# Latent keys turned by VectorE in blocks and carried by ScalarE, with all engine loops written out

**Profile.** One profiled execution on the slowest core, in us unless ns is written; L12 is line 12 of the kernel. 1 busy time (PEld: TensorE's weight loads), 2 busy tenths in 40 slices (PEclk: granted clock), 3 DMA queues, 4 the chain that ended last, 5 costly groups with the idle time before them and its releaser, 6 DMA issues.

```text
span 1402.2 us, 20187 instructions
## 1 busy us (share of the span) xinstructions
PE 1395.2 (99%) x6648; PEld 1169.4 (83%) x6648; DVE 1046.5 (75%) x1969; ACT 706.6 (50%) x1032; POOL 102.5 (7%) x67
## 2 busy tenths in 40 slices
PE   9999999999999999999999999999999999999999
PEld 6888888888888888888888888888888888888887
DVE  6767767747667868877877877887887788789653
ACT  6555555646544544544544454544454445454442
POOL 0101001000010001000101100101010110010000
PEclk9999999999999999999999999999999999999999
DMA  9653544455556545645654654565556456555544
GB/s 355 232 173 125 166 143 142 147 190 179 183 187 203 191 151 180 205 155 180 182 194 149 197 181 163 183 198 167 166 188 189 159 186 194 160 181 190 171 165 150
DMA packets 71233, 252.49 MB, mean 180 GB/s; under 512 B 7904, under 2 KB 8288, under 8 KB 71136
## 3 DMA queue, kind: packets, MB, share of 16 engines
q1 hardware_dynamic: 70704, 249.95, 54.7%
q10 hardware_dynamic: 432, 1.31, 0.3%
HBM read 249.14 MB, written 2.10 MB: 179 GB/s over the span
## 4 chain that ended last, share of the span: by engine, by line
PE 94%; DVE 2%; issue 2%; ACT 1%; DMA 0%; POOL 0%; SPq 0%; DVEq 0%; POOLq 0%
PE acc L1271 85%; PE turn L1303 1%; PE score L1514 1%; PE pv_bank L1536 1%; PE score L1519 1%; PE pv_bank L1540 1%; DVE qT L1180 1%; PE pv_bank L1315 1%; PE score L1411 1%; PE score L1413 1%; DVE w_lo L794 1%; PE turn L1397 0%; DMA raw<-in_w_in 0%; PE og_bank L1323 0%; POOL rms L426 0%
## 5 line engine op out<-in xcount | busy, mean ns | idle before, releaser
L794 DVE TENSOR_TENSOR w_lo<-raw,w_hi 128x1024 fp32r<-128x1024 f32 x463 | 574.2, 1251 | 205.9 <-ACT w_hi L478 196.9
L478 ACT ACTIVATE w_hi<-raw 128x1024 fp32r<-128x1024 f32 x463 | 482.4, 1050 | 397.2 <-PE acc L1271 386.0
L1271 PE MATMUL acc<-w_hi,xa_hi 128*128 128x512 f32 x956 | 378.7, 396 | 0.6 <-DVE w_lo L794 0.4
L1271 PE MATMUL acc<-w_hi,xa_lo 128*128 128x512 f32 x956 | 372.8, 390 | 0.0
L1271 PE MATMUL acc<-w_lo,xa_hi 128*128 128x512 f32 x956 | 372.2, 389 | 0.0
L1271 PE MATMUL acc<-w_hi,xb_hi 128*128 128x512 f32 (+1 forms) x640 | 249.4, 390 | 0.0
L1271 PE MATMUL acc<-w_hi,xb_lo 128*128 128x512 f32 (+1 forms) x640 | 245.9, 384 | 0.0
L1271 PE MATMUL acc<-w_lo,xb_hi 128*128 128x512 f32 (+1 forms) x640 | 245.5, 384 | 0.0
L1271 PEld LDWEIGHTS acc<-w_hi,xa_lo 128*128 128x128 f32 x956 | 179.4, 188 | 37.9
L1271 PEld LDWEIGHTS acc<-w_hi,xa_hi 128*128 128x128 f32 x956 | 179.6, 188 | 37.5 <-issue 1.3
L1271 PEld LDWEIGHTS acc<-w_lo,xa_hi 128*128 128x128 f32 x956 | 179.7, 188 | 35.3
(11 more groups left out here) (178 smaller groups left out, 1061.4 us busy)
## 6 DMA issues: line engine op xcount, KB each, us to landing
raw<-in_w_b SPq DMA_DIRECT2D x320, 512.0 KB, 3.6
raw<-in_w_out_a SPq DMA_DIRECT2D x32, 512.0 KB, 3.3
raw<-in_w_out_b SPq DMA_DIRECT2D x32, 512.0 KB, 3.3
raw<-in_w_gate SPq DMA_DIRECT2D x30, 512.0 KB, 3.6
raw<-in_w_kv SPq DMA_DIRECT2D x16, 512.0 KB, 4.3
raw<-in_w_in SPq DMA_DIRECT2D x15, 512.0 KB, 6.2
raw<-in_w_q SPq DMA_DIRECT2D x16, 384.0 KB, 3.0
res<-in_x_tok SPq DMA_DIRECT2D x4, 512.0 KB, 7.8
```

What stands on the lines that cost most here:

```text
L478: nc.scalar.activation(w[0][:, s, 0:width], raw[:, s, 0:width], ACT.Copy).then_inc(hi_ready, 1)
L794: nc.vector.tensor_tensor(w[1][:, s, 0:width], raw[:, s, 0:width], w[0][:, s, 0:width].bitcast(F32), ALU.subtract).then_inc(lo_ready, 1)
L1271: last = nc.tensor.matmul(out, x(a), y(b), start=start and k == 0, stop=stop and k == 2, **more)
```

**Old kernel.**

| what | us |
|---|---|
| median of 3 runs | 1404.21 (1403.74 to 1404.41) |
| the profiled execution | 1404.01 |
| its span, first to last instruction | 1402.2 |
| PE busy | 1395.2 |
| DVE busy | 1046.5 |
| ACT busy | 706.6 |
| POOL busy | 102.5 |

**Task.**

```python
u = rms_norm(h, ln) @ w_in                      # q latent | kv latent | rope key | gate
q = (rms_norm(c_q, ln_q) @ w_q_up).reshape(B, S, 16, 192)
kv = (rms_norm(c_kv, ln_kv) @ w_kv_up).reshape(B, S, 16, 256)
k = concatenate([kv[..., :128], broadcast(k_pe)], -1);  v = kv[..., 128:]
q, k = rms_norm(q, g_q), rms_norm(k, g_k)       # per head, then rope on the last 64
h = h + (causal_attention(q, k, v) * silu(gate)) @ w_o
...
k_sh, v_sh = shared_kv(h, ...)                  # 3 groups x 16 heads x 128
h = h + (merge(dilated_attention(g) for g in (1, 4, 16)) * silu(gate)) @ w_o
```

**Modification.**

1. The four turns of the latent keys on TensorE go (`heads=0` in the call of `mla_turn`), and so does ScalarE's copy from `turn` to `kT`. The rope part stays as it was.
2. In slot 2 VectorE transposes the key half of `rows` in place, 128 x 512 in one instruction, which turns each 32 x 32 block where it lies.
3. ScalarE carries the blocks to their partitions: 16 copies of 32 partitions x 128 elements a pair, in slots 3 to 7 (3, 3, 4, 3, 3), in the last pair in slots 3 to 5 (5, 5, 6), each time after `highs` and the tanhs.
4. The gain of the keys is multiplied into the gain of the queries once, in the set-up.
5. All `Fori` loops are written out.
6. `b_blocks` turns two groups of `K01` with one instruction (16 instead of 32 a pair), and the 16 instructions of `Q2GATE` all stand in slot 0.

```diff
+def key_turns(s, steps):
+    first = {3: 0, 4: 5, 5: 10} if steps == LAST_STEPS else {3: 0, 4: 3, 5: 6, 6: 10, 7: 13}
+    if s not in first:
+        return range(0)
+    return range(first[s], min([n for n in first.values() if n > first[s]], default=16))
...
             def mla_keys(i, par):
+                if i:
+                    act.wait_ge(key_turned, i)
...
                 act.wait_ge(turn_full, rnd + 1)
-                nc.scalar.activation(kT[:, base:base + 512], turn[:], ACT.Copy, scale=gn("k_nope"))
...
+            def mla_key_moves(i, par, s, steps):
+                if s == 3:
+                    act.wait_ge(key_blocks, i + 1)
+                for n in key_turns(s, steps):
+                    a, b = n // 4, n % 4
+                    src = rows[a * QUAD:(a + 1) * QUAD, MLA_CHAIN_0 % 2, :, 0:2 * P]\
+                        .rearrange("p t (u d) -> p t u d", d=P)[:, :, :, b * QUAD:(b + 1) * QUAD]
+                    dst = kT[b * QUAD:(b + 1) * QUAD, par * 768:par * 768 + 512]\
+                        .rearrange("p (u t d) -> p t u d", t=TILES, d=P)[:, :, :, a * QUAD:(a + 1) * QUAD]
+                    last = nc.scalar.activation(dst, src, ACT.Copy)
+                    if n == 15:
+                        last.then_inc(key_turned, 1)
...
                     if s == 3 and par:
                         mla_gate_tanhs(i)
+                    mla_key_moves(i, par, s, steps)
...
-            with act.Fori(0, (PAIRS - 4) // 2) as t:
+            for t in range(0, (PAIRS - 4) // 2):
...
                     mla_attend(i, par, s, later, fill)
+                    if s == 2:
+                        dve.wait_ge(rows_ready, i * 2 + (MLA_CHAIN_0 + 1))
+                        keys = rows[:, MLA_CHAIN_0 % 2, :, 0:2 * P]
+                        nc.vector.transpose(keys, keys).then_inc(key_blocks, 1)
...
-            with dve.Fori(0, (PAIRS - 2) // 2) as t:
+            for t in range(0, (PAIRS - 2) // 2):
...
-                if s < 2:
-                    for n in range(8 * s, 8 * s + 8):
+                    for n in range(16):
                         last = b_blocks(Q2GATE, 3, n)
-                    if s == 1:
-                        last.then_inc(blocked, 1)
+                    last.then_inc(blocked, 1)
...
                         if u == 0:
+                            pe.wait_ge(key_turned, pair + 1)
                             pe.wait_ge(turn_read, mla_round(i, 1))
...
-                        mla_turn(i * 2 + MLA_CHAIN_0, MLA_CHAIN_0 % 2, mla_round(i, 1) if later else 4, og_bank, P, 2 * P)
+                        mla_turn(i * 2 + MLA_CHAIN_0, MLA_CHAIN_0 % 2, mla_round(i, 1) if later else 4, og_bank, P, 2 * P, 0)
```

**After the run.** The edit hardly moved the run time (+0.34%).

| | before | after |
|---|---|---|
| median of 7 runs, us | 1404.19 (1403.74 to 1404.41) | 1408.6 (1408.31 to 1409.42) |
| ratio, 95% interval | | 1.0034 [1.0025, 1.0043] |
| the profiled execution, us | 1404.01 | 1409.42 |
| its span, us | 1402.2 | 1407.5 |

The change costs 4.4 us, 0.3% of the time and clear of the interval. The profiled execution of after lies 0.8 us above its median. By 14 us, ahead of the latent layer, it is already 0.74 us later than the one of before.

A forecast was written before the change was run, and what follows sets the result against it. TensorE was taken as the bound, with the attention chain through VectorE and ScalarE arriving just in time; 1404.0 + 6.9 (latent layer) - 2.1 (loops and blocks) = 1408.8 us, range 1401.0 to 1413.5.

The forecast's parts named there:

- What bounds the kernel: Whole kernel: TensorE is the bound, with no margin, as the attention chain through VectorE and ScalarE arrives just in time.
- Part 1: TensorE, latent layer: four 128x128 turns per pair go, freeing 0.44 us a pair, 3.5 us in all.
- Part 2: VectorE, step 2: the added transpose takes 0.65 us (0.44 to 0.87), and this edit costs nothing.
- its walk: ScalarE, odd pair: queue followed from u0's exp at 207.95 to u0's store at 217.6; mask of u3 0.85 us later.
- Part 3: ScalarE, latent layer: sixteen moves of 0.305 us, 4.9 us a pair, without overlap, delay the attention chain to `og`.
- an exp as releaser: Sign of being wrong: an exp or probT as last releaser would mean the step order, not the store, decides.
- the price of the other pairs: Latent layer: each even pair 0.7 us longer, each odd pair including pair 1 0.85 us longer.
- Rival (a): ScalarE's moves overlap, 0.19 us each; 1401.2 us in all, chance 0.17.
- Rival (b): Chain to `og` has more give, or VectorE catches up; all 3.5 and 2.1 us won, 1398.4 us, chance 0.06.
- (c): ScalarE's moves take 0.40 us each; 5.5 us more, 1414.3 us, chance 0.15.
- (d): Dilated scores: waits at L1514 stay because the blocks, not the back-edge, are late; 1410.9 us, chance 0.10.
- Part 4: Loops and last-query blocks: written-out loops remove two waits at L1514, bundled blocks the third, -2.1 us.

The follow-up runs named there:

- kernel 7: The change with no moves in slot 5 of the pairs with 8 steps (3, 3, 0, 5, 5), last pair unaltered: 1402.52 us, ratio 0.999.
- kernel 9: The change with the transpose in slot 3 and the moves late (4 in slot 6, 6 in slot 7, 6 in the next pair's slot 0): 1399.16 us.
- kernel 4: The change with VectorE's transpose one slot later, behind the maximum of u0: 1407.04 us, ratio 1.0023.
- kernels 5: kernel 2 plus sixteen unread 32x128 ScalarE copies in the moves' slots: quadrants changing 1411.81 us, ratio 1.0058; all in one quadrant 1403.89 us, ratio 1.0.
- kernel 1: The kernel before with only its loops written out: 1402.42 us, ratio 0.999.
- kernel 2: The change with the latent keys turned by TensorE again, written-out loops and bundled blocks kept: 1402.40 us, ratio 0.9989.
- Kernel 3: kernel 2 with `og` ahead of the low part in VectorE's list beside the last projection: 1401.43 us, ratio 0.9982.
- kernel 6: The change with moves ordered by destination: destination quadrant kept for four moves, source quadrant changing each time: 1408.63 us, ratio 1.0035.

**Why the prediction was right and where it was wrong.**

The forecast was 1408.8, the median is 1408.6, and the profiled execution 1409.42. That is closer than its terms were, and the closeness is luck. The latent layer was forecast 0.95 us too dear (+6.9, measured +5.95), the loops and blocks 0.6 us too good (-2.1, measured -1.5), and the two errors nearly cancel. One step, that the transpose costs nothing, was wrong as well.

**What bounds the kernel** held. TensorE had no margin beneath it, and one chain through ScalarE and VectorE decided; where it was left alone (pairs 1 to 6 of kernel 7, all pairs of kernel 9), the waits at `og` went.

**Part 1** held. Pair 0 has no attention beside it, and the distance of its rope turn to before fell from +0.74 to +0.30 (76.44 against 76.14 at that point), by 0.44 us; kernel 9 gains 0.40 us a pair in pairs 1 to 6.

**Part 2, "this edit costs nothing", missed.** The transpose took 0.70 us, inside the bounds of 0.44 to 0.87. The sentence weighed the exp of u0 against its old place only, where the copies of `kT` had held it up; it never asked how early the exp could start without them. Against kernel 4 the transpose isn't free. In pair 5 the score starts at 208.57 here, the exp at 210.40, 1.83 later, and it waits 0.57 us for VectorE's maximum; in kernel 4, where the transpose stands behind the maximum, the exp starts 1.54 after the score (208.49 for 206.95), and the rope turn of pair 6 comes 27.60 us after that of pair 5 instead of 27.87. The score of the change, then ScalarE and TensorE of kernel 4:

```profile
208.57 0.39 PE L1442 MATMUL score<-kT,qT 128*128 128x128 f32 x2
```

```profile
208.49 0.40 ACT L542 ACTIVATE prob<-prob,top_neg 128x128 f32<-128x128 f32 x1 [0.29 <-DVE top_neg L902]
```

```profile
206.95 0.39 PE L1442 MATMUL score<-kT,qT 128*128 128x128 f32 x2
...
207.39 0.38 PE L1431 MATMUL og_bank<-ident,rows 128*128 128x128 f32 x2
...
234.99 0.38 PE L1431 MATMUL og_bank<-ident,rows 128*128 128x128 f32 x2
```

That is 0.29 us earlier at the head of the chain and 0.27 at its end; over all pairs 1.3 to 1.6 us. The sum was not hurt by it, since its walk started at the delayed exp (207.95): the price was in it, under part 3's name.

**Part 3** held in mechanism, and in size in pairs 3, 5 and 7. A move costs 0.32 us from start to start for the forecast 0.305, and lasts 0.307 for 0.292. The Trainium skill (VectorE: DVE Perf Modes, section on the TRN2 errata) has 224 cycles plus the elements over a speed factor, at 1.2 GHz, for ScalarE from SBUF to SBUF; for 128 elements and a factor of 1 that is an estimate of 293 ns. The copies in one quadrant agree, 293 ns; with the quadrants changing the trace has 14 ns more, and the measurement decides. The path was as walked: from the score of u0 to the mask of u3 in pair 5 it is 0.88 us longer (12.66 for 11.78), forecast 0.85. Inside it two small errors cancel: the exp started 0.20 us earlier after its score than the walk had it (1.83 for 2.03), and from there to the store of u0 took 0.28 us longer (9.98 for 9.70). Pairs 3 and 5 grew by 0.80 and 0.81, forecast 0.85. The last pair grew by 3.16 us from its rope turn on; less the 0.44 of its own turns that is 2.72, forecast 2.7. But there TensorE didn't wait at `og` alone (1.09 us): the forecast had named an exp as releaser as a sign of being wrong, and the exp of u3 is one (0.66 us at 279.90). It stands behind the same late mask, so the chain is the same one, met earlier.

The term that was too large is the price of the other pairs: 0.49 to 0.53 in the even ones (27.60 for 27.07 in pair 4), forecast 0.7, and 0.52 in pair 1, forecast 0.85. In pair 4 the mask of u3 is 0.61 late (12.39 for 11.78) for 0.7. Pair 1 lasts 27.61 us in the change and in kernel 4 alike, so there the transpose cost nothing. The latent layer came to +5.95 us by the trace, where the forecast had +6.9.

Rival (a), moves that overlap, named a real price: copies in one quadrant cost 1.5 us instead of 9.4 (kernels 5). The change of quadrant at each move rules it out. Rival (b) falls with the 5.9 us at L1354, (c) with the 0.32 us from start to start, (d) with kernel 1, where writing out the loops took two of the three waits away.

**Part 4 missed**: -1.5 us (kernels 1 and 2) where -2.1 was forecast. In the trace of after, the distance to before falls from +6.69 at the first dilated score to +4.42 at the one beside the last projection, 2.3 us, where the forecast had 2.1, with 1.13 of it where the back-edges were and 1.14 at the bundled blocks. But 0.88 is given back 7 us later, at the turn that waits for `og`, in the last projection. The step that failed is "written-out loops take away the first two, and the sixteen blocks in one slot the third": the third wait was taken away, but the forecast never asked what arrives next in the same queue: `og`, for which TensorE idles 0.8 us. Kernel 3 shows that price, 1.0 us (1401.43 for 1402.40).

**The sum.** Start of the execution +0.74, latent layer +5.95, loops and blocks -2.27, given back +0.88: 5.3 us, the difference of the spans (1407.5 - 1402.2). In medians, by the distances to before, 5.9 - 1.5 = 4.4.

**What to carry to other kernels.**

The price of work that is moved onto an engine with idle time is set by what stands behind it in that engine's queue, not by the engine's busy share. With sixteen copies of 0.3 us a pair, some ahead of the store of u0, the change lost about 6 us net; with all of them behind that store it won 3.2 us (1399.16 against kernel 2's 1402.40), both on a ScalarE at 53%. The stores of u1 to u3 still came behind the copies there, and nobody waited for them. So walk the queue, find the instruction whose delay reaches the bounding engine, and put the new work behind that one. And when a wait is taken away, look up the next arrival at the same engine before counting the gain: here it was 7 us further on and took three quarters of the gain back (0.88 of 1.14).

**What was not expected of the hardware.**

- ScalarE's copies of 32 x 128 overlap by 0.1 us only while neither the source's nor the destination's group of 32 partitions changes (0.20 against 0.32 us from start to start, 293 against 307 ns each, kernels 5). A changed source alone is enough (kernel 6), and a changed destination alone (the change).
- Idle time of TensorE that the trace put down to "issue" (0.8 us) was a wait for a VectorE instruction: it went when that instruction came 1.2 us earlier (kernels 2 and 3).
- The 128 x 512 transpose in place takes 704 ns, 1.6 times the 435 ns of a 32 x 256 one, for twice the elements in each partition.
